# Two-head attention groups: values and denominators as one 64-column product per head in a block of their own; gate sums and the last group's buffers in other places

### Which function is being tuned?

```python
h = _layernorm(x) * (1 + scale) + shift
P = h @ W_in                                   # 4 A heads (two maps each), 8 B heads of 64 columns
yA = DiffAttention(P_A) * silu(gate_A)         # group g = 0..3: one A head, its two maps share the values
# group g = 4..7: two B heads, each with its own 64 columns of values
logits = q @ k.T + cf[q] - cf[k]               # causal
p = softmax(logits); o = p @ v                 # per head
yB = o * silu(gate_B)
y = concat(yA, yB) @ W_out
x = LN(alpha * x + gate * y) * ln_g + ln_b     # gate = silu(c) @ w_ada[:, 2*DM:] + b
```

### Which lines change?

The values of a B group are, for each tile and head, a product of that head's 64 value columns with that head's probabilities, written to partitions 0 to 63 or 64 to 127 of `po`; the spread of the denominators is done likewise. Both stand in one block after `K, 0` of the next group, and not between the steps of `K, 0` and `K, 1`. `finish_group` works on all 128 partitions at once. VectorE's order in the groups is changed around the gate sums; SyncE's order is not. In the last group the `w_out` tiles lie in other places, four `wo_hi` come ahead of the exponentials, and GpSimd takes `y_lo` of seven groups and three `wo_lo` ahead of its last sums.

```diff
-                pe.matmul(by_map(po)[:, :, OWN * t:NQ], v[:, t, :], score_tile(t), start=(t == 0), stop=(t == NTT - 1))
+                for m in range(2):
+                    rows = slice(m * QK, (m + 1) * QK)
+                    pe.matmul(po[rows, OWN * t:NQ], v[:, t, rows], score_tile(t)[:, m, :], start=(t == 0), stop=(t == NTT - 1))
...
 def spread_sum(g):
-                pe.matmul(dst[:, :], ones[:, :], acc_den[:, :, :].rearrange("p m q -> p (m q)"), start=True, stop=True).then_inc(misc_done, 1)
+                if kinds[g] == "A":
+                    pe.matmul(dst[:, :], ones[:, :], acc_den[:, :, :].rearrange("p m q -> p (m q)"), start=True, stop=True).then_inc(misc_done, 1)
+                    return
+                for m in range(2):
+                    rows = slice(m * QK, (m + 1) * QK)
+                    ins = pe.matmul(dst[rows, 0:NQ], ones[:, rows], acc_den[:, m, :], start=True, stop=True)
+                ins.then_inc(misc_done, 1)
...
-                    project("K", g + 1, 0, between=lambda k: values(g, k))
-                    project("K", g + 1, 1, between=lambda k: values(g, NTT // 2 + k))
-                    project("K", g + 1, 2)
+                    project("K", g + 1, 0)
+                    for t in range(NTT):
+                        values(g, t)
                     spread_sum(g)
-                    project("K", g + 1, 3)
+                    for ch in range(1, NC):
+                        project("K", g + 1, ch)
...
 def finish_group(g):           # VectorE, B kind
-                    link(dve.reciprocal(inv[rows[0]], den[rows[0], 0:NQ]))
-                    dve.reciprocal(inv[rows[1]], den[rows[1], NQ:2 * NQ]).then_inc(dn_read, 1)
+                    dve.reciprocal(inv, den[:, 0:NQ]).then_inc(dn_read, 1)
...
-                    link(dve.tensor_tensor(y_t[rows[0], g, :], both[rows[0], 0, :], inv[rows[0]], ALU.mult))
-                    dve.tensor_tensor(y_t[rows[1], g, :], both[rows[1], 1, :], inv[rows[1]], ALU.mult).then_inc(po_read, 1)
+                    dve.tensor_tensor(y_t[:, g, :], po[:, 0:NQ], inv, ALU.mult).then_inc(po_read, 1)
...
 for g in range(GROUPS - 1):    # VectorE, after normalize_head
+                if g == 2:
+                    take_gate_columns(0)
+                if step:
+                    add_gate(step + 2)
                 if kinds[g] == "A":
                     mix_maps(g)
                 silu_gate(g)
...
                 if step:
-                    add_gate(step + 2)
                     add_gate(step + 3)
+                if kinds[g] == "A":
+                    invert_denominator(g)
+                if step:
+                    add_gate(step + 4)
                 finish_group(g)
...
-                if step:
-                    add_gate(step + 4)
                 split_w_lo(block_of("V", g + 1))
...
 # GpSimd, end
-            for g in range(GROUPS):
+            for g in range(GROUPS - 1):
                 sum_probs(g)
...
+            for g in range(GROUPS - 1):
+                pool.wait_ge(yt_hi_done, g + 1)
+                pool.tensor_tensor(y_lo(g), y_t[:, g, :], y_hi(g).bitcast(F32), ALU.subtract).then_inc(yt_ready_p, 1)
+            for n in range(HALF - 1):
+                split_wo_lo(n)
+            sum_probs(GROUPS - 1)
+            split_wo_lo(GROUPS - 1)
```

More of the change, by code:

```diff
@@ L310, in build @@
         yt_hi_done = sem("yt_hi_done")
-        yt_ready = sem("yt_ready")
+        yt_ready_p = sem("yt_ready_p")
+        yt_ready_d = sem("yt_ready_d")
         gate_row = sem("gate_row")
@@ L359, in wo_raw @@
         def wo_raw(n):
-            return late_slot(late_lo, 0, n) if n < HALF else late_slot(late_hi, 1, n - HALF)
+            return late_slot(late_hi, 0, n) if n < HALF else late_slot(late_lo, 1, n - HALF)
         def wo_hi(n):
-            return late_slot(late_lo_r, 1, n) if n < HALF else late_slot(late_hi_r, 2, n - HALF)
+            return late_slot(late_hi_r, 1, n) if n < HALF else late_slot(late_hi_r, 2, n - HALF)
         def wo_lo(n):
-            return late_slot(late_lo_r, 2, n) if n < HALF else late_slot(late_lo_r, 3, n - HALF)
+            return late_slot(late_hi_r, 0, n) if n < HALF else late_slot(late_lo_r, 1, n - HALF)
         def y_hi(g):
-            return late_hi_r[:, g, 3 * CH:3 * CH + NQ]
+            return late_lo_r[:, g, 0:NQ]
         def y_lo(g):
-            return late_hi_r[:, g, 3 * CH + NQ:4 * CH]
+            return late_lo_r[:, g, NQ:CH]
         def halves(t):
@@ L382, in build @@
         gain_b, bias_b = (halves(w_raw[:, i].rearrange("p k n -> p (k n)")) for i in (2, 1))
-        z_out = [wo_raw(HALF + rt) for rt in range(2)]
+        z_out = [late_slot(late_lo, 2, rt) for rt in range(2)]
         AHEAD = 3
@@ L419, in wo_lo_on_dve @@
         def wo_lo_on_dve(n):
-            return n < HALF
+            return HALF - 1 <= n < GROUPS - 1
         def wo_split(n):
@@ L609, in split_wo_lo @@
                 pool.wait_ge(wo_hi_done, n + 1)
-                pool.wait_ge(proj_done, len(JOBS))
                 pool.tensor_tensor(wo_lo(n), wo_raw(n), wo_hi(n).bitcast(F32), ALU.subtract).then_inc(wo_ready_p, 1)
-            for g in range(GROUPS):
+            for g in range(GROUPS - 1):
                 sum_probs(g)
[L615 to L620, removed]
+                split_lo(block_of("Q", g + 1))
+                split_lo(block_of("G", g + 1))
+            for g in range(GROUPS - 1):
[5 more added lines that the diff above has]
+            split_wo_lo(GROUPS - 1)
         @block.scalar
@@ L781, in split_y_hi @@
                 if g == 0:
+                    act.wait_ge(proj_done, job("G", GROUPS - 1) + 1)
                     act.wait_ge(y_ready, A_HEADS)
                     act.wait_ge(po_read, GROUPS - 1)
-                    act.wait_ge(proj_done, len(JOBS))
                 if g == GROUPS - 1:
@@ L822, in _ @@
                 take_scores(g, t)
+                if t + 1 < NTT:
+                    split_y_hi(t - NTT // 2)
             take_v(g, 1)
+            for n in range(HALF):
+                split_wo_hi(n)
             exponentials(g, range(2))
             take_v(g, 2)
-            split_wo_hi(0)
             exponentials(g, range(2, 10))
-            split_wo_hi(1)
+            split_wo_hi(HALF)
+            split_wo_hi(HALF + 1)
             take_v(g, 3)
             exponentials(g, range(10, NTT))
[L831 to L836, removed]
+            split_wo_hi(HALF + 2)
+            split_wo_hi(HALF + 3)
             split_y_hi(GROUPS - 1)
@@ L1116, in finish_group @@
                 u = use("DN", g)
-                den, both = misc[u % 2], by_map(po)
+                den = misc[u % 2]
                 dve.wait_ge(misc_done, u + 1)
                 if kinds[g] == "B":
-                    rows = [slice(m * QK, (m + 1) * QK) for m in range(2)]
-                    link(dve.reciprocal(inv[rows[0]], den[rows[0], 0:NQ]))
-                    dve.reciprocal(inv[rows[1]], den[rows[1], NQ:2 * NQ]).then_inc(dn_read, 1)
+                    dve.reciprocal(inv, den[:, 0:NQ]).then_inc(dn_read, 1)
                     dve.wait_ge(dn_read, g + 1)
                     link(dve.tensor_tensor(inv, inv, gate_t[:, :], ALU.mult))
-                    link(dve.tensor_tensor(y_t[rows[0], g, :], both[rows[0], 0, :], inv[rows[0]], ALU.mult))
-                    dve.tensor_tensor(y_t[rows[1], g, :], both[rows[1], 1, :], inv[rows[1]], ALU.mult).then_inc(po_read, 1)
+                    dve.tensor_tensor(y_t[:, g, :], po[:, 0:NQ], inv, ALU.mult).then_inc(po_read, 1)
                     dve.wait_ge(po_read, g + 1)
                     return
-                dve.reciprocal(tmp, den[:, 0:NQ]).then_inc(dn_read, 1)
-                dve.wait_ge(dn_read, g + 1)
                 dve.wait_ge(po_done, g + 1)
@@ L1134, in finish_group, with invert_denominator @@
                 dve.tensor_tensor(tmp, o_t, o_t, ALU.mult).then_inc(sq_ready, 1)
+            def invert_denominator(g):
+                dve.reciprocal(tmp, misc[use("DN", g) % 2][:, 0:NQ]).then_inc(dn_read, 1)
+                dve.wait_ge(dn_read, g + 1)
             def mix_maps(g):
@@ L1166, in split_y_lo @@
                 dve.wait_ge(yt_hi_done, g + 1)
-                dve.tensor_tensor(y_lo(g), y_t[:, g, :], y_hi(g).bitcast(F32), ALU.subtract).then_inc(yt_ready, 1)
+                dve.tensor_tensor(y_lo(g), y_t[:, g, :], y_hi(g).bitcast(F32), ALU.subtract).then_inc(yt_ready_d, 1)
             def split_wo_lo(n):
                 dve.wait_ge(wo_hi_done, n + 1)
-                dve.wait_ge(proj_done, job("V", GROUPS - 1, 2) + 1)
                 dve.tensor_tensor(wo_lo(n), wo_raw(n), wo_hi(n).bitcast(F32), ALU.subtract).then_inc(wo_ready_d, 1)
@@ L1217, in _ @@
                 silu_gate(g)
-                if g in (2, 4):
-                    take_gate_columns((g - 2) // 2)
+                if g == 4:
+                    take_gate_columns(1)
                 if step:
-                    add_gate(step + 2)
                     add_gate(step + 3)
```

(18 more changed lines are left out.)

### Where does the old version spend its time?

One profiled execution on the slowest core, in us unless ns is written; L12 is line 12 of the kernel. 1 busy time (PEld: TensorE's weight loads), 2 busy tenths in 40 slices (PEclk: granted clock), 3 DMA queues, 4 the chain that ended last, 5 costly groups with the idle time before them and its releaser, 6 DMA issues.

```text
span 691.0 us, 8913 instructions; the slowest of 8 cores (681.7 to 691.0 us)
## 1 busy us (share of the span) xinstructions
PE 635.2 (92%) x3080; PEld 501.1 (73%) x3080; DVE 431.8 (62%) x973; ACT 252.6 (37%) x579; POOL 188.7 (27%) x203
## 2 busy tenths in 40 slices
PE   1677999999999979997999999999999999999995
PEld 0255777888688858886788778787878787878773
DVE  5588864566657745875568585526632564164987
ACT  2335754340443033422342254216420553053900
POOL 0113681170107010611034013401250116010760
PEclk9978999999999989999899999999999999999998
DMA  8997001030202030203001200101010101006401
GB/s 242 334 329 209 1 1 61 1 77 1 76 16 77 15 92 0 92 1 106 1 24 69 84 9 3 59 1 61 1 62 0 62 0 62 1 30 183 184 0 62
DMA packets 20269, 46.53 MB, mean 67 GB/s; under 512 B 1920, under 2 KB 6272, under 8 KB 20224
## 3 DMA queue, kind: packets, MB, share of 16 engines
q1 hardware_dynamic: 20224, 45.95, 21.0%
HBM read 44.90 MB, written 1.05 MB: 66 GB/s over the span
## 4 chain that ended last, share of the span: by engine, by line
PE 79%; DVE 9%; DMA 4%; ACT 3%; issue 2%; SPq 1%; POOL 0%; DVEq 0%; ACTq 0%
PE proj L1389 19%; PE proj L1390 18%; PE proj L1391 18%; PE st L1457 9%; PE po L1499 3%; DMA w_ada_sb<-in_w_ada 2%; PE po L1495 2%; PE misc L1480 2%; DMA y_t<-in_w_gate 2%; DVE late_hi_r L1167 1%; DVE k_t L937 1%; PE po L1473 1%; PE st L1319 1%; PE misc L1505 1%; DVE h_hi L895 1%
## 5 line engine op out<-in xcount | busy, mean ns | idle before, releaser
L1389 PE MATMUL proj<-h_hi,w_hi 128*128 128x512 f32 (+1 forms) x608 | 279.0, 459 | 7.9 <-DVE w_lo L908 7.9
L1390 PE MATMUL proj<-h_lo,w_hi 128*128 128x512 f32 (+1 forms) x608 | 226.6, 373 | 0.0
L1391 PE MATMUL proj<-h_hi,w_lo 128*128 128x512 f32 (+1 forms) x608 | 226.4, 372 | 0.0
L1389 PEld LDWEIGHTS proj<-h_hi,w_hi 128*128 128x128 f32 x608 | 116.1, 191 | 34.5 <-issue 10.8
L1390 PEld LDWEIGHTS proj<-h_lo,w_hi 128*128 128x128 f32 x608 | 116.1, 191 | 23.6 <-issue 10.6
L1391 PEld LDWEIGHTS proj<-h_hi,w_lo 128*128 128x128 f32 x608 | 115.3, 190 | 20.9
L567 POOL TENSOR_TENSOR w_lo<-w_raw,w_hi 128x512 fp32r<-128x512 f32 x32 | 41.6, 1321 | 191.8 <-ACT w_hi L642 191.8
L605 POOL TENSOR_TENSOR acc_den<-scores,acc_den 128x448 f32<-128x448 f32 (+6 forms) x112 | 87.9, 785 | 16.9 <-ACT scores L713 0.7
L1457 PE MATMUL st<-q_pad,k_t 128*128 128x512 f32 (+15 forms) x256 | 84.4, 412 | 7.1 <-ACT q_pad L675 6.5
L666 ACT ACTIVATE k_t<-proj 128x512 f32<-128x512 f32 x32 | 19.1, 597 | 164.5 <-PE proj L1391 161.1
L1457 PEld LDWEIGHTS st<-q_pad,k_t 128*128 128x128 f32 x256 | 48.5, 192 | 19.8 <-ACT q_pad L675 7.8
(11 more groups left out here) (203 smaller groups left out, 831.2 us busy)
## 6 DMA issues: line engine op xcount, KB each, us to landing
w_raw<-in_w_blocks SPq DMA_DIRECT2D x32, 512.0 KB, 3.7
w_ada_sb<-in_w_ada SPq DMA_DIRECT2D x16, 512.0 KB, 17.0
early_hi<-in_x SPq DMA_DIRECT2D x8, 512.0 KB, 12.7
y_t<-in_w_gate SPq DMA_DIRECT2D x16, 256.0 KB, 3.6
late_lo<-in_x SPq DMA_DIRECT2D x4, 512.0 KB, 11.4
late_lo<-in_w_out SPq DMA_DIRECT2D x4, 512.0 KB, 6.8
late_hi<-in_w_out SPq DMA_DIRECT2D x4, 512.0 KB, 7.6
y_t<-in_x SPq DMA_DIRECT2D x2, 512.0 KB, 18.8
```

Source lines behind the costliest of these rows:

```text
L1389: pe.matmul(out_ap, w_hi[:, b % 2, k, :], hi, start=(k == 0), stop=False)
L1390: pe.matmul(out_ap, w_hi[:, b % 2, k, :], lo, start=False, stop=False)
L1391: ins = pe.matmul(out_ap, w_lo[:, b % 3, k, :], hi, start=False, stop=(k == KT - 1))
```

### What were the times without the change?

| what | value |
|---|---|
| median of 3 runs | 689.5 us (689.12 to 690.72) |
| the profiled execution's own time | 692.87 us |
| its span, slowest core (all 8 cores) | 691.0 us (681.7 to 691.0) |
| busy PE / PEld / DVE / ACT / POOL | 635.2 / 501.1 / 431.8 / 252.6 / 188.7 us |
| granted TensorE clock, mean of each core | 0.969 to 0.979 |
| chain that ended last | PE 79%, DVE 9%, DMA 4%, ACT 3%, issue 2% |
| page, B values (L1499), matmuls | 128 records, 38.3 us busy, mean 400 ns |
| waits, PE proj L1389 for DVE w_lo L908 | 7.9 us in 3 times, longest 3.4 us |
| waits, PE proj L1563 for DVE late_hi_r L1167 | 1.2 us, once |

### Faster or slower?

Run time went down by 0.93%.

| | before | after |
|---|---|---|
| median, runs side by side | 689.31 us | 682.99 us (682.56 to 683.41) |
| ratio | | 0.9907, 95% interval 0.9887 to 0.9926 |
| span of the profiled execution, slowest core | 691.0 us | 681.5 us |
| the profiled execution's own time | 692.87 us | 683.35 us |
| PE busy | 635.2 us | 620.2 us |

What follows compares the result with a forecast made beforehand. The prediction took TensorE to bound the kernel where the change acts. Its terms summed as 689.5 - 9 + 2.7 - 1.5 = 681.7 us; it said 682.5 us, range 678.5 to 689.0 us.

Steps and rivals of the forecast that it cites:

- TensorE bounds the B groups, and the gain hangs on the halves working at once: B groups: TensorE never idle for long; columns streamed stay the same, so gain needs both array halves working at once.
- Three us a group, 9 us in all: Groups 4 to 6: value products, costing 7.9 us, take 5 us as a block; denominators save 0.4 us.
- the narrow ones stay near one load: Value block of B groups: wide tiles halve, narrow tiles still take about one weight load; block estimated at 5 us.
- The order of the gate sums costs 0.9 us three times, 2.7 us: Groups 1 to 3: finishing, two 0.43 us operations, comes between the late fifth gate tile's add and the split TensorE awaits.
- The last group gives 1.5 us, since its values then wait for GpSimd's sums: Last group: shorter block mostly not cashed, denominators wait for GpSimd's sums; only a 1.2 us late wait and little more goes.
- The other side: the halves share one path for weights: B groups: 64 loads per group need 7.9 us or more, no gain there; about 692 us; slower given chance 0.15.
- the 0.8 us on top: Whole kernel: the terms summed to 681.7 us, but the stated forecast was 682.5 us.
- one turn in and out of it: Value block of B groups: going in and out was priced at a few tenths of a us.

### Why the prediction came out right, with three terms mis-sized

The main cause of the outcome is that the two heads' 64-column products run in the two halves of the array at the same time: sixteen tiles' values and their denominators take 4.1 us less in each of groups 4 to 6, 12.4 us in all. With both heads' products sent to the same half and all else as changed, the block's 64 passes take 7.7 us instead of 3.9 and the kernel 693.5 us instead of 683.0. About half of the gain is given back, as TensorE now waits longer in groups 2 to 4, and the clock that is low around a wait adds 0.7 us to each us of waiting.

**TensorE bounds the B groups, and the gain hangs on the halves working at once.** Right. A late group is shorter by the block's whole saving, 70.60 to 66.46 us on every core. The Trainium skill's page "TensorE: Matmul & The Clock Gate" says in its section "The mechanism" that products on different tiles of the array overlap and start about 4 ns apart. The trace agrees that they overlap; here the two of a pair start 6 to 7 ns apart.

**Three us a group, 9 us in all.** The mechanism was right, the size too small: 12.4 us. The step that failed is "the narrow ones stay near one load", which made the block 5 us; it took 3.9 us. I took the duration of a weight load as the least distance of two products. But loads of 137 ns overlap each other: four products of the narrowest tile, with four loads, start within about 0.06 us, and the next tile's follow 0.1 us after the first. Even in one half such passes start 58 ns apart, and with 128 columns about 100 ns.

**The order of the gate sums costs 0.9 us three times, 2.7 us.** The place and sign were right, the size too small by more than half: with that order alone put back the kernel took 676.5 us, 6.5 us less than with the whole change. The finishing does stand between a late tile of `w_gate` and the split that TensorE waits for. But the waits grew by 3.4 us (in group 2 of the slowest core one of the two operations took 1.03 us and not 0.43), and at each wait the granted clock was 0.5 for 3.4 or 6.8 us, which the sum had left out. The part of that time in which TensorE worked grew from 9.7 to 14.1 us a core, and half of the growth, 2.2 us, is lost again. These 5.6 us compare single traced executions of the two kernels; the 6.5 us is timed over several. The same page, in its section "HAM oscillation — how this bites in real kernels", says that a wait for data between stretches of matmuls lets the clock fall, so that the next stretch begins slow; the trace agrees, with a mean clock of 0.55 in the 5 us in which a wait of 3.5 us ended.

**The last group gives 1.5 us, since its values then wait for GpSimd's sums.** Nearly right in size (1.0 us), and the wait came as described: 3.4 us. What it hides is that two terms stand against each other. With the old products in the new block and all buffers moved the last stretch took 78.0 us, 2.3 us under the 80.3 us of before; with the faster products it takes 79.3 us. Speed that ends in a wait of 3.4 us and a slow clock was worse than none. With the spread two groups later in the output projection the stretch took 75.1 us and the kernel 679.7 us.

**The other side: the halves share one path for weights.** It did not come to pass, as the loads overlap: loads of the two halves start 7 ns apart, and 64 of them start within 3.9 us where this step wanted 7.9.

So the time of 682.5 us was met (682.99 us) by terms that erred both ways: 3.4 us too little gain in the B groups, 3.8 us too little loss in the A groups, 0.5 us too much gain at the end. That they cancel is luck, and the terms themselves add up to 681.7 us; for the 0.8 us on top no reason was given. What the prediction did not weigh was what the products would do outside a block: it priced one turn in and out of it, at a few tenths. With the new products between the steps of K, as the old ones were, the kernel took 700.5 us: each turn from 128-column to 64-column products and back costs 0.38 us. The Trainium skill's page "TensorEngine Tiling (Array Packing)", section "Key Properties", says that a change of the tiling mode drains the engine; the 0.33 us between a K product and the 64-column product behind it, against 0.23 us among K products, agrees.

### What carries over to other kernels?

Two products that use 64 of 128 output columns each can run side by side in the two halves of the array, if the two stand next to each other and all such pairs in one run; between full-width products each visit costs 0.38 us, more than the 0.23 us that a tile saves here on average (3.6 us over sixteen). Before you give an engine that is off the path another order, follow each of its late inputs back to the queue that issues the load: here two lines of the load order, swapped, took the changed kernel from 683.0 to 666.3 us, more than the change itself had brought (6.3 us). What the same swap gives the kernel before was not run. And charge a wait of TensorE with the slow clock around it: in this kernel 9.6 us of waits came with 14.1 us of work at the lower clock, and without both groups 2 to 4 were 17.1 us shorter.

### What did the runs show of the hardware that I had not expected?

- Weight loads of 64 columns last 137 ns but start about 7 ns apart in different halves and 58 ns apart in the same half, so a load's duration says little of the rate. Loads of 128 columns last 190 ns and start down to 110 ns apart.
- Much shorter waits than the 3.4 us ones came with the low clock too, but not always: before the change a core waited 1.46 us for `w_lo` in group 2, and from shortly before that wait's end its clock was 0.5 for 3.4 us; in group 4, at a wait of 1.41 us, it stayed up. Both waits had one of 0.90 us ahead of them.
- A partner in the other half costs a product nothing: pairs of 240 columns start every 196 ns, single ones in one half every 202 ns, although in the pair two operands stream at once.
